# Two transformer blocks: order of the norm in the mixers, of weight splits, of the gather and of the last expert's columns

### What is the reference?

```python
def modulate(x, g, shift, scale):
    y = x * rsqrt(mean(x * x, -1) + EPS) * g
    return y * (1 + scale) + shift

def expert_choice_ffn(h, w_router, w_gate, w_up, w_down):    # 16 experts, 32 rows each
    aff = softmax(h @ w_router)
    g, idx = top_k(aff.transpose(0, 2, 1), 32)
    xs = h[idx]
    a, u = xs @ w_gate, xs @ w_up                            # 1024 x 1024 for each expert
    y = (silu(a) * u) @ w_down * g
    return zeros.at[idx].add(y)

# end of each layer of the first block
e = rmsnorm(p[i] @ ple_w_proj[i], ple_post_norm_g[i])
h = h + e * sigmoid(rmsnorm(h, ple_norm_g[i]) @ ple_w_gate[i])

# a layer of the second block
hx, hc = modulate(x, ...), modulate(ctx, ...)
px, kvc = hx @ w_in, hc @ w_in[:, K_OFF:]                    # hc @ w_in for all columns in layer 0
x = x + g1 * (concat(fourier, pool, attention) @ w_out)
x = x + g2 * expert_choice_ffn(modulate(x, ...), ...)
# in layer 0 the same for ctx
```

### What was edited?

- Mixers: VectorE and ScalarE norm the two sides in turn for each k, in place of the whole context side and then the token side; only one low part is made ahead of the norm, the roots come before the next high parts, the square root's table is loaded earlier, the scales are computed earlier, the order of the sides' roots is turned in layer 1, and fewer `pe_warm` matmuls stand ahead of the projection.
- First block's end (the embeddings' gate): ScalarE splits the next weights ahead of the high parts of x; the parts of p are made after the first group of the feed-forward and not after the second.
- Gather: for the last side, only the columns of experts 0 to 7 are gathered ahead, in turn with expert 0's gate product; those of experts 8 to 15 follow after expert 0's down product. The transposes of the weighted one-hots follow too.
- Last expert: the down weights lie by columns in memory (512, 256 and 256 columns), and the product, its eviction, the return to the tokens and the sum are done in three pieces.

```diff
 # act_ple
-                if j == 6:
+                if j < 6:
+                    act_hi(AHEAD + 1)
+                else:
+                    if l:
+                        act.activation(junk[:, 0:1], sm("eps"), ACT.Sqrt).then_inc(*A.mark())
                     act_square(tag, x8, 4, 2, 0, ("x", tag, 4))
-                    act_hi(1)
...
 # pe_mixer
-            for side in (1, 0):
-                if side == l:
+            for side in (0, 1) if l else (1, 0):
+                if side == 0:
                     pe_warm(5 if l else 6)
...
-            pe_warm(9 if l else 7)
+            pe_warm(4 if l else 2)
...
 # act_mixer
+            for side in (0, 1) if l else (1, 0):
+                act_root(("mix", l, side), rooms[side], table=False)
             act_hi(AHEAD)
-            for side in (1, 0):
-                act_root(("mix", l, side), rooms[side], table=side == 1)
-            for side in (1, 0):
-                act_norm(("mix", l, side), lambda k: m2H[:, k, side, :], mod(l, 0, side), far_room if side else wk8)
+            for k in range(8):
+                for side in (1, 0):
+                    act.wait_ge(*at(("y", ("mix", l, side), k)))
+                    act.activation(m2H[:, k, side, :], (far_room if side else wk8)[:, k, :], ACT.Identity, bias=mod(l, 0, side)[:, k:k + 1]).then_inc(
+                        *A.mark(("nH", ("mix", l, side), k)))
...
 # dve_mixer
-            dve_lo(AHEAD)
-            for side in range(2):
-                dve_scales(l, "n1", 1, side)
-            for side in (1, 0):
+            dve_lo(1)
+            for side in (0, 1) if l else (1, 0):
                 dve_rstd(("mix", l, side), rooms[side])
             dve.wait_ge(*at("ctx landed"))
-            for side in (1, 0):
-                dve_norm(("mix", l, side), src[side], s1[:, 8 * side:8 * side + 8], rooms[side], lambda k: m2H[:, k, side, :], lambda k: m2L[:, k, side, :],
-                         mod(l, 0, side), far_room if side else wk8)
+            dve.wait_ge(*V.now())
+            turns = [(k, side) for k in range(8) for side in (1, 0)]
+            for n in range(16 + 3):
+                if n == 9:
+                    dve_lo(AHEAD)
+                if n < 16:
+                    k, side = turns[n]
+                    dve.scalar_tensor_tensor((far_room if side else wk8)[:, k, :], src[side][:, k, :], s1[:, 8 * side + k:8 * side + k + 1], rooms[side],
+                                             ALU.mult, ALU.mult).then_inc(*V.mark(("y", ("mix", l, side), k)))
+                if n >= 3:
+                    k, side = turns[n - 3]
+                    dve.wait_ge(*at(("nH", ("mix", l, side), k)))
+                    dve.scalar_tensor_tensor(m2L[:, k, side, :], (far_room if side else wk8)[:, k, :], mod(l, 0, side)[:, k:k + 1],
+                                             m2H[:, k, side, :].bitcast(F32), ALU.add, ALU.subtract).then_inc(*V.mark(("nL", ("mix", l, side), k)))
...
 # pe_moe
-            for side in range(nside):
+            def gather(side, k, e0, n, banks_):
+
+                ps, before = banks_.take(("xs", l, side, k, e0), ("xs out", l, side, k, e0))
+                pe.wait_ge(*before).wait_ge(*at(("rowsL", l, side, k // 4, 1))).wait_ge(*at(("hot", l, side)))
+                for t in range(2):
+                    p = hot[side][:, t * 512 + 32 * e0:t * 512 + 32 * (e0 + n)]
+                    pe.matmul(ps[:, 0:32 * n], rowsH[l][:, t, k * 128:(k + 1) * 128], p, t == 0, False)
+                    ins = pe.matmul(ps[:, 0:32 * n], rowsL[l][:, t, k * 128:(k + 1) * 128], p, False, t == 1)
+                ins.then_inc(*P.mark(("xs", l, side, k, e0)))
...
+            def last_down(piece, down, X):
+
+                c, base, cols = down[min(piece, 1)], (0, 0, 2048)[piece], LAST[piece][1]
+                n = cols // groups
...
+                pe.wait_ge(*before).wait_ge(*at(("part landed", c, 0) if piece == 1 else ("landed", c)))
+                for k in range(8):
+                    for h in range(groups):
+                        ins = pe.matmul(ps[w * h:w * h + w, 0:n], X(k), of[:, k, h * n:(h + 1) * n], k == 0, k == 7)
...
+                    if first:
+                        gather(last, 0, 0, 8, fg)
                     pe.wait_ge(*before)
                     for k in range(8):
+                        if first and k < 7:
+                            gather(last, k + 1, 0, 8, fg)
...
+                if e == NE - 1:
+                    if l:
+                        pe_warm(4)
+                    pe.wait_ge(*at(("aT out", l, e)))
+                    last_down(0, down, hid_of(i2))
+                    last_down(1, down, hid_of(i2))
+                    back_of_last(0)
+                    last_down(2, down, hid_of(i2))
+                    back_of_last(1)
+                    back_of_last(2)
+                    continue
...
+                if e == 0:
+                    for k in range(8):
+                        gather(last, k, 8, 8, bg)
+                    for s in range(nside):
+                        for t in range(2):
+                            pe_transposes(("PgT", l, s, t), [Y[s][:, t * 512 + i * 128:t * 512 + (i + 1) * 128] for i in range(4)], [("Pg", l, s)],
+                                          bg, ("PgT out", l, s, t))
...
             for u in range(first, first + NB):
-                parts_from[u] = (("back", l, NE - 1, nside - 1, 6),)
+                parts_from[u] = (("up", l, NE - 1),)
```

More of the change, by code:

```diff
@@ L584, in dve_low @@
                     *V.mark(("nL", tag, q)))
[L586 to L606, removed]
         def act_sums(tag, src):
@@ L1289, in dve_ffn @@
                     dve_ada_sums(l)
+                    if l:
+                        for side in range(2):
+                            dve_scales(0, "n1", 1, side)
                 if j0 == 8:
@@ L2300, in pe_moe @@
             pe_warm(3)
-            for side in range(nside):
-                for k in range(8):
[L2303 to L2310, removed]
-                        rows(1, k // 4)
+            def gather(side, k, e0, n, banks_):
[6 more added lines that the diff above has]
+                ins.then_inc(*P.mark(("xs", l, side, k, e0)))
@@ new lines, in pe_moe @@
+            for side in range(last):
+                for k in range(8):
+                    gather(side, k, 0, 16, fg)
+                    if k % 4 == 3:
+                        rows(1, k // 4)
+            hid_of = lambda i: (lambda k: aT[i][:, k % nj * 128 + k // nj * w:k % nj * 128 + k // nj * w + w])
+            def last_down(piece, down, X):
+                c, base, cols = down[min(piece, 1)], (0, 0, 2048)[piece], LAST[piece][1]
+                n = cols // groups
+                of = slots[W.chunks[c][6]][:, base:base + 8 * cols].rearrange("p (k n) -> p k n", k=8)
+                ps, before = fg.take(("down", l, NE - 1, piece), ("y out", l, NE - 1, piece))
+                pe.wait_ge(*before).wait_ge(*at(("part landed", c, 0) if piece == 1 else ("landed", c)))
+                for k in range(8):
+                    for h in range(groups):
+                        ins = pe.matmul(ps[w * h:w * h + w, 0:n], X(k), of[:, k, h * n:(h + 1) * n], k == 0, k == 7)
+                ins.then_inc(*P.mark(("down", l, NE - 1, piece), *((("free", c),) if piece != 1 else ())))
@@ new lines, in back_of_last @@
+            def back_of_last(piece):
+                for s in range(nside):
+                    for k in LAST[piece][2]:
+                        ps, before = fg.take(("back", l, NE - 1, s, k), ("x", "moe", l, NE - 1, s, k))
+                        pe.wait_ge(*before).wait_ge(*at(("y", l, NE - 1, piece, 0))).wait_ge(*at(("y", l, NE - 1, piece, 1)))
+                        for i in range(2):
+                            ins = pe.matmul(ps[:, i * 256:(i + 1) * 256], Y[s][:, (k + i) * 128:(k + i + 1) * 128], PgT[:, s, NE // 4 - 1, :], True, True)
+                        ins.then_inc(*P.mark(("back", l, NE - 1, s, k)))
@@ L2319, in pe_moe @@
                         pe_warm(3)
-                    ps, before = fg.take((what, l, e), (what + " out", l, e))
+                    first = e == 0 and what == "gate"
+                    ps, before = (bg if first else fg).take((what, l, e), (what + " out", l, e))
+                    if first:
+                        gather(last, 0, 0, 8, fg)
                     pe.wait_ge(*before)
                     for k in range(8):
-                        pe.wait_ge(*at(("landed", cc[k // 4]))).wait_ge(*at(("xs out", l, nside - 1, k)))
+                        if first and k < 7:
+                            gather(last, k + 1, 0, 8, fg)
+                        pe.wait_ge(*at(("landed", cc[k // 4]))).wait_ge(*at(("xs out", l, last, k, e // 8 * 8)))
                         for h in range(groups):
@@ L2345, in pe_moe @@
                     lhs = aT[i2][:, k % nj * 128 + k // nj * w:k % nj * 128 + k // nj * w + w]
```

(125 more changed lines are left out.)

31 lines of the change are left out of this document (10 added, 21 removed).

### What does the profiler show before the change?

One profiled execution on the slowest core, in us unless ns is written; L12 is line 12 of the kernel. 1 busy time (PEld: TensorE's weight loads), 2 busy tenths in 40 slices (PEclk: granted clock), 3 DMA queues, 4 the chain that ended last, 5 costly groups with the idle time before them and its releaser, 6 DMA issues.

```text
span 2238.3 us, 30358 instructions
## 1 busy us (share of the span) xinstructions
PE 1905.1 (85%) x13398; PEld 1334.5 (60%) x13398; DVE 928.8 (41%) x1596; ACT 685.2 (31%) x1092; POOL 4.1 (0%) x11
## 2 busy tenths in 40 slices
PE   6999999889899999999899987878799975565656
PEld 5589999878777999976664322223256642222322
DVE  5866665766665665664442111101065510010101
ACT  5345444644434544544422100000044310000000
POOL 0000000000000000000000000000000000000000
PEclk9999999999999999999999999999999998788888
DMA  6664445442468444423237999999933689999998
GB/s 255 231 261 172 171 159 217 160 151 76 158 230 314 170 151 182 177 73 155 89 138 308 427 428 427 428 427 427 427 150 151 277 363 427 427 427 427 427 426 348
DMA packets 45075, 606.54 MB, mean 271 GB/s; under 512 B 5136, under 2 KB 5264, under 8 KB 6800
## 3 DMA queue, kind: packets, MB, share of 16 engines
q1 hardware_dynamic: 43776, 597.61, 65.6%
q0 software_dynamic: 880, 4.98, 0.7%
q10 hardware_dynamic: 288, 2.02, 0.2%
HBM read 603.54 MB, written 1.05 MB: 270 GB/s over the span
## 4 chain that ended last, share of the span: by engine, by line
PE 50%; DMA 30%; DVE 12%; ACT 6%; issue 1%; SPq 0%; DVEq 0%
PE ps L86 49%; DMA m_free_slot<-moe_down 6%; DMA m_free_slot<-moe_gate 6%; DMA m_free_slot<-moe_up 5%; DMA m_ring<-moe_down 3%; DMA m_ring<-moe_up 3%; DVE m_WL L95 2%; DMA m_ring<-moe_gate 2%; DMA m_more<-moe_up 2%; DMA m_more<-moe_gate 1%; ACT m_mix_sc L92 1%; DVE m_od_low L101 1%; ACT m_WH L92 1%; PE ps L89 1%; DMA m_ring<-ev_in 1%
## 5 line engine op out<-in xcount | busy, mean ns | idle before, releaser
L95 DVE TENSOR_TENSOR m_WL<-m_ring,m_WH 128x1024 fp32r<-128x1024 f32 (+1 forms) x269 | 319.8, 1201 | 236.1 <-ACT m_WH L92 234.9
L92 ACT ACTIVATE m_WH<-m_ring 128x1024 fp32r<-128x1024 f32 (+1 forms) x269 | 273.8, 1033 | 115.3 <-PE ps L86 104.1
L86 PE MATMUL ps<-m_nH,m_WH 128*128 128x256 f32 x936 | 235.1, 288 | 17.6 <-ACT m_WH L92 17.6
L86 PE MATMUL ps<-m_nL,m_WH 128*128 128x256 f32 x936 | 235.1, 287 | 4.4 <-DVE m_nL L101 4.3
L86 PE MATMUL ps<-m_more,m_moe_sc 128*32 128x256 f32 (+1 forms) x1344 | 178.5, 512 | 64.3 <-DMA m_more<-moe_up 35.0
L86 PEld LDWEIGHTS ps<-m_nH,m_WH 128*128 128x128 f32 x936 | 181.3, 194 | 21.2 <-ACT m_WH L92 18.4
L86 PEld LDWEIGHTS ps<-m_nL,m_WH 128*128 128x128 f32 x936 | 181.3, 194 | 7.5 <-DVE m_nL L101 6.3
L86 PE MATMUL ps<-m_ring,m_moe_sc 128*32 128x256 f32 (+1 forms) x1024 | 138.2, 524 | 50.7 <-DMA m_ring<-moe_up 34.3
L86 PEld LDWEIGHTS ps<-m_more,m_moe_sc 128*32 128x32 f32 (+1 forms) x1344 | 64.3, 131 | 175.6 <-issue 76.9
L92 ACT ACTIVATE m_moe_sc<-ps 32x512 f32<-32x512 f32 (+3 forms) x86 | 40.2, 473 | 374.7 <-PE ps L86 363.5
L107 DVE COPY m_moe_sc<-ps 32x512 f32<-32x512 f32 (+1 forms) x64 | 35.2, 550 | 282.5 <-PE ps L86 281.5
(11 more groups left out here) (315 smaller groups left out, 3147.9 us busy)
## 6 DMA issues: line engine op xcount, KB each, us to landing
m_more<-moe_up SPq DMA_DIRECT2D x30, 2048.0 KB, 35.5
m_more<-moe_down SPq DMA_DIRECT2D x29, 2048.0 KB, 35.4
m_more<-moe_gate SPq DMA_DIRECT2D x28, 2048.0 KB, 34.4
m_ring<-ada SPq DMA_DIRECT2D x24, 2048.0 KB, 7.5
m_ring<-moe_gate SPq DMA_DIRECT2D x23, 2048.0 KB, 34.5
m_ring<-moe_up SPq DMA_DIRECT2D x21, 2048.0 KB, 35.9
m_ring<-moe_down SPq DMA_DIRECT2D x20, 2048.0 KB, 35.4
m_ring<-ffn_down SPq DMA_DIRECT2D x16, 1408.0 KB, 5.8
```

The source lines that it names most:

```text
L86: return Issued() if self.dry else self.e.matmul(out, lhsT, rhs, start=start, stop=stop, skip_group_check=skip)
L92: return Issued() if self.dry else self.e.activation(*a, **k)
L95: return Issued() if self.dry else self.e.tensor_tensor(*a)
```

### How fast was the old version?

| | us |
|---|---|
| Median of 3 executions | 2241.22 |
| Lowest and highest | 2235.59, 2243.6 |
| The profiled execution | 2239.57 |
| Its span | 2238.3 |
| PE busy | 1905.1 (85%) |
| DVE busy | 928.8 (41%) |
| ACT busy | 685.2 (31%) |

### Did it help?

New time over old: 0.9874, so faster.

| | before | after |
|---|---|---|
| Median of 4 executions | 2242.41 us | 2211.56 us |
| Lowest and highest | 2235.59, 2244.07 | 2206.11, 2215.12 |
| Span of the profiled execution | 2238.3 us | 2209.6 us |
| PE busy | 1905.1 us | 1899.4 us |
| Mean granted clock | 0.96 | 0.959 |

The ratio is 0.9874, with a 95% interval of 0.9853 to 0.9895. That ratio is 28.3 us; the two medians differ by 30.9 us and the two profiled spans by 28.7 us. In the later series beside the experiments the kernel before had medians of 2239.0 us (19 executions) and 2239.66 us (13), so the gain is known to some 3 us. 2217 us was forecast, and the range of 2208 to 2230 us holds the time.

A forecast was written before the change was run, and what follows sets the result against it. Limits alternate: the weight stream in the expert layers, the norm, projection and attention chain in the mixers before them. 8 + 10.5 + 2.5 + 4.5 = 25.5 us, taken as 24 for small new waits, gave 2217 us, range 2208 to 2230.

The forecast's parts named there:

- the mixers with their lead-in: Mixers of layers 0 and 1: interleaved norms and an earlier first norm save 8 and 10.5 us.
- The projection starts with the token side: Mixers: key-value projection starts 2 to 2.5 us after the first norm, not 9.4 and 8.6; TensorE keeps about 6.5 us each.
- The first norm comes 1.5 us earlier in layer 0 and 4 us in layer 1: Mixers: fewer weight splits and scales ahead; in layer 1 also the table load and last expert's sums; 1.5 and 4 us.
- The gather in two parts: Expert layers: half a gather ahead frees the first slot 4.5 us sooner; 2 us given back in layer 0; 2.5 and 4.5 us.
- The last expert by columns gains nothing at the end: Kernel's end: only the returning product's last quarter stays behind the last weights, but columns cost about as much; nothing gained.
- The feed-forwards did not appear in the sum: First block's feed-forwards: the prediction had no term for them and claimed no saving there.
- The rival of the forecast: Projection waits for VectorE at each pair, gather and columns stall the stream; ends at 2250 us; slower by over 0.3%: 0.02.

### Why the time came out as forecast in direction, and 5 us lower

The main cause of the measured gain is the order of the norm in the two mixers. With the sides normed one after the other again, the changed kernel took 2224.5 us in place of 2211.56, 12.9 of the 30.9 us; with the turns alone the kernel before went from 2239.66 to 2231.45 us (ratio 0.9957, 9.6 us). The second cause, the parts of p made earlier, is one that the forecast left out.

The time lies in the forecast range partly by luck, as the errors have both signs. Between the two traces the terms of the forecast gave 20.8 us where their sum was 25.5 us: 8.9 and 7.0 us in the mixers with their lead-in, -0.3 us with the gather of layer 0, 3.9 us with that of layer 1, 1.3 us at the end. The two feed-forwards gave 9.1 us and the first embeddings' gate 1.1 us that were in no term. The start of the kernel and the mixer of the first block's second layer (the odd mixer), which the change leaves alone, took 2.3 us back: 28.7 us.

- *The projection starts with the token side, which VectorE norms last; in turns TensorE gains 6.5 us in each mixer.* Right in mechanism, and in size by the undone change. Undone, it cost 6.3 us in each layer by the traces; made alone, it gave 4.9 and 6.1 us. The waits that I read, 9.4 and 8.6 us after the first norm, are where pieces of the chain begin; the first product stands earlier, 7.6 us after the first norm in both layers, and 2.3 and 1.6 us after it in the changed kernel. In layer 0, before and after:

```profile
975.08 0.47 PE L86 MATMUL ps<-m_WH,m_m2H 128*128 128x512 f32 x1 [1.84 <-ACT m_m2H L92]
...
956.92 0.80 PE L86 MATMUL ps<-m_WH,m_m2H 128*128 128x512 f32 x1
```

  The clock has a part in it that I left out. With the order undone and few matmuls of no use ahead, TensorE waited 3.4 and 2.6 us in layer 0, the granted clock fell to 0.50, and the same products took 1.4 us more than in the kernel before. In layer 1 the clock fell in the kernel before too (0.50 from 1658 to 1660 us), and stayed at 1.00 in the changed one. The page "TensorE: Matmul & The Clock Gate" of the Trainium skill, Part 1, has two states, 1.2 and 2.4 GHz; the trace agrees, with 0.50 and 1.00 in these rows.
- *The first norm comes 1.5 us earlier in layer 0 and 4 us in layer 1.* The sizes missed. In layer 0, counted from the same point in the second feed-forward, it came 5.0 us earlier (138.9 to 133.9 us): besides the weight split and the scales, in the embeddings' gate TensorE waited 0.3 us for a high part of weights in place of 2.5 us, since ScalarE splits them ahead of x, and the clock stayed at 1.00 where it had been at 0.57 and 0.58 for two steps of 2 us. The forecast had nothing for that wait. In layer 1, counted from the last up product of the experts, it came 1.8 us earlier (33.3 to 31.5 us). There the sums of the last expert began 3.3 us earlier (15.6 to 12.3 us after that product), but with the sums of squares for the next norm they took 14.7 us in place of 10.5: ScalarE loads the root's table (1.28 us) and splits two units (1.89 us) between the squares, and VectorE waited 1.4 us for one of these squares. That is argued from the timeline; no kernel was run with the table load and the splits behind the squares. The mixers with their lead-in gave 8.9 and 7.0 us where 8 and 10.5 were forecast.
- *The gather in two parts gives 2.5 us in layer 0 and 4.5 us in layer 1.* Wrong in layer 0, where it gave nothing that the traces can tell (0.3 us between the changed kernel and the one with the gather in one part, -0.3 us against the kernel before). The stream did start 2.5 us earlier, but the postponed half and its transposes, now behind expert 0's down product, hold back the slots of expert 1, and the stream lost 2.9 us, at 326 and 217 GB/s for 8 us in place of 427. I had given 2 us back for this out of 4.5; the first of these numbers was too small and the second too large. With the gather in one part in that layer the hole was gone, the start 2.8 us later and the time the same (2210.46 us). In layer 1, where an expert costs TensorE some 6 us (three products of 2 us, as against 7 us each in layer 0), the stream starts again 3.8 us earlier, of which about 3 us are left when it is at full rate, and gather and stream were 3.9 us shorter in this pair of traces. No run undid the gather in layer 1, so that this is its work is read from the traces alone.
- *The last expert by columns gains nothing at the end.* Between the last weight packet and the end this pair of traces has 8.8 and 7.5 us, a gain of 1.3 us; two other traces with each end have 8.7 and 8.8 us against 7.6 and 9.1 us, so it is worth 1.3 us or less, and no run took it apart. I charged the narrower products as much as the returning product saved. The last 32 products of 64 columns (64 records) took 1.36 us, hardly more than the 1.07 us of the 8 products of 256 columns (16 records) that stood behind the last packet before, and only four of the eight sums were left behind them, 1.74 us in place of 3.46.
- *The feed-forwards did not appear in the sum.* This is the step that failed: a term put at nothing that measured 9.1 us in the traces, more than the 5 us by which the forecast was too high. The diff moved the split of p from the second group to the first; I read it as bookkeeping. In the kernel before it stood right ahead of the projection that reads it, behind the second group's last conversions, so TensorE waited 2.1 + 0.4 us in each feed-forward, and lost about 1.4 us more at the half clock (three matmuls of no use in the wait kept the clock at 1.00, and the stretches were 1.4 and 1.5 us shorter). With this move alone the kernel before took 2233.06 us in place of 2239.0 (ratio 0.9972), and the two feed-forward stretches were 4.3 and 5.0 us shorter. One question about TensorE's waits in the first 900 us would have shown it.

The rival of the forecast was a projection that waits at each pair and a stream that stops for longer than it starts early. In the changed kernel TensorE waited in the projection once in layer 0 (0.9 us) and twice in layer 1 (0.7 and 0.9 us), at the first products. The stop of the stream came true in layer 0, where it just about cancelled the early start.

What stays open: how the 1.1 us of the first embeddings' gate and the rest of layer 0's 8.9 us (4.0 us beside the turns) divide between the splits ahead of x, the roots and the scales. The wait for the high part of weights alone is 2.2 us shorter, and if the half clock behind it cost the 1.4 us that it cost behind the wait for p, that makes 3.6 us, an estimate. But the kernel with the turns alone also had a low clock at its projection, which is in the 4.0 us as well. No run here took those apart.

### What carries over to other kernels?

For each operand that a product reads, ask when it was written in each engine's order, not only when its inputs were there: a conversion that depends on nothing recent belongs one stage ahead; here its wait of 2.5 us cost 4.3 us, with the half clock behind it. If a consumer needs all producers' first tiles, interleave the producers; and when such a wait goes, look again at the matmuls that filled it, and once more if it comes back. For a stream through a ring of slots look at each free and not only at the first: in layer 0 work moved from ahead of the first free to ahead of the seventh, the stream started 2.5 us earlier and lost 2.9 us there. And compare single traces by stretches between markers, with a third and fourth trace beside them: the first 187 us alone, the same work, differed by up to 6.6 us.

### What did the runs show of the hardware beyond that?

Behind a wait of TensorE of 2.4 us the granted clock was 0.58 and 0.57 for two steps of 2 us, and three fp32 matmuls on an identity, each 0.9 us, kept it at 1.00. A wait of such a length was not always followed by that: behind waits of 1.8 and 0.5 us ahead of the projection in the second block's layer 0, and behind one of 3.0 us for weights at 2216 us, the kernel before kept 1.00.

The odd mixer's start varied between kernels that are the same up to it. It has no long wait, but TensorE is busy in pieces ahead of it. In the kernel before and in the one with the wait for p filled, the chain's piece of 444 matmuls took 54.96 and 54.94 us, with the clock at 1.00 at its start; in the five other kernels it took 56.6 us, and the three of them read in steps of 2 us (the changed one, the one with p moved alone, the one with layer 0's gather in one part) show 0.50 in one step. Another of the five is the kernel with the turns alone, whose program is that of before up to this point:

```profile
530.40 56.59 PE ps L86 x444
```

So the 1.6 us that the odd mixer took more in the changed kernel, and with p moved alone, need no cause in either change: the clock alone can put them between two traces. The page "TensorE: Matmul & The Clock Gate" of the Trainium skill, Part 1, says that the monitor's window is free-running and meets a kernel in another phase from run to run, which fits.

Narrow products were cheap: 64 matmul records of 64 columns (two records for each fp32 product), on four groups of 32 columns of the array, took 1.08 us once and 1.36 us another time, 17 to 21 ns for each.
